# A transformer block with attention and experts on one core: contiguous row copies, a rearranged router tail, and another order of the products in an expert

## The chip, the core and the metric

The kernel runs on one core of a Trainium2 chip. The metric is the device time of one execution in microseconds, as the median of several runs; less is better. Times in the trace count from the start of the profiled span.

## What is computed

One layer of a decoder over 512 tokens of width 1024, all in float32: an RMS norm, dilated attention with 16 heads, and a mixture of experts. Only the last part and the seam ahead of it are touched:

```python
x = x + dilated_attention_mixer(h, ...)
h = rms_norm(x, norm_ffn)
g_logits = h @ w_group + b_group              # 8 groups: the best one is taken
e_logits = h @ w_expert + b_expert            # 64 experts: the best two of that group
gates = p_group * softmax(top two)
for each expert e: y = (silu(xs @ w_gate[e]) * (xs @ w_up[e])) @ w_down[e]     # xs: the tokens that chose e
x = x + gate-weighted sum of y per token
```

w_gate and w_up are 1024x512 per expert, w_down is 512x1024: 2 MiB each, 64 experts, so 6 MiB per expert and 384 MiB in all.

## The kernel before

Five engines run their own programs, written out by hand, and meet at semaphores. SP issues the DMAs, PE multiplies, ACT and DVE move and transform, POOL helps.

**Attention and the router.** Work on attention goes in 32 units (`UNITS`, n = 0 to 31) of two heads and one tile of 128 tokens, with three more turns of the loop (n = 32 to 34) in which the last units drain. Each engine has one loop over n; what a turn does stands in it in a fixed order. Into its last third the products with the output weights (`mix`, added to the residual by DVE in `add_mix`, L1202) and the router of the first three tiles are woven. For a tile, PE turns the residual (`turn_x2`, L708), ACT stores it (`store_x2T`, L1008) and sums its squares (`square_x2`, L1015), PE multiplies it with the router's weights (`route`, L719). The last tile follows behind the loop. DVE finds the candidates of the best group (`candidates`, L1226) and the two best experts (`choose`, L1252), for tiles 0 to 2 together and for tile 3 alone; `then` (L1214) makes each step wait for the one before. PE counts ranks (`ranks`, L773), DVE turns ranks into 0/1 matrices (`find_ranks`, `pick_set`), and PE gathers the token rows for the first four experts with them (`gather_first`, L782): 24 products for tiles 0 to 2, and 8 for tile 3. The rows that it gathers are written by ACT in `rows_for_gather` (L1053), which reads the residual with a step of eight elements, since the weights of an expert hold row 8p+k on partition p.

**The experts.** Experts go in sets of four, each with 32 token slots. For one expert PE does, in `set_pass` (L829): `combine` of a tile with the results of the set before (L822), gate and up (L864), a transpose of the hidden rows (L871), down (L885), and its part of the gather for the set after (L817). The last lines behind the loop add the last set's results to the four tiles.

**The weights' ring.** The ring has eight places of 2 MiB and one extra. SP fills all nine as attention leaves their memory (L519 to L535); the next load, of the fourth expert's gate weights, waits until the first expert's gate product is done:

```python
for n in range(RING + 1, LOADS):
    wait_used(last_held(piece_of(n, True), n), 0)      # gate_psum, up_psum, down_psum
    load(n, 0, first_turn=True)
```

From the third set on a loop uses six places in the same way. SP's program is a single queue: a load that waits holds all later ones.

Of the kernel before, what the change touches and what calls it, by code (L numbers as in the profile page):

```python
# [102 lines left out]
def constants():  # L103
# [9 lines left out]
        slot=np.tile(np.arange(SLOTS), (P, 1)),  # L113
# [5 lines left out]
def trunk(nc, x, x_turned, params, w_pairs, w_gate, w_up, w_down, out):  # L119
    ctx = ExitStack()  # L120
    with ctx:
# [141 lines left out]
        ranked = rview(TILES, EXPERTS)  # L263
# [172 lines left out]
        gate_v = w_gate.rearrange("e (p k) n -> e p (k n)", k=CHUNKS)  # L436
        up_v = w_up.rearrange("e (p k) n -> e p (k n)", k=CHUNKS)
        down_v = w_down
# [122 lines left out]
        def _(pe):  # L561
# [146 lines left out]
            def turn_x2(i, half):  # L708
                pe.wait_ge(mix_done, mix_number(1, i, 1) + 1)
# [72 lines left out]
            def gather_first(tiles):  # L782


                for c in range(CHUNKS):
# [15 lines left out]
            gather_first(range(TILES - 1))  # L801
# [4 lines left out]
            last.then_inc(rank_psum, 1)  # L806
            pe.wait_ge(h2_done, TILES)
# [21 lines left out]
            def set_pass(sets, first_turn):  # L829

                other = (sets + 1) % 2
                for e in range(SET):
# [15 lines left out]
                    if e == 0:  # L848
                        pe.wait_ge(y_done_act, done + 1)
                        pe.wait_ge(y_done_dve, done + 1)  # L850
                        pe.wait_ge(spread_done, sets + 1)
                    for half in range(2):
                        pe.wait_ge(added, done * 2 + (half + 1))
                        combine(e, half, other, to=COMBINE_BANK[half])

                    if first_turn and done == 0:
                        pe.wait_ge(xT_done, SET)
                    for what, n in enumerate((n_gate, n_up)):
                        wait_landed(n)
# [8 lines left out]
                        last.then_inc((gate_psum, up_psum)[what], 1)  # L868

# [19 lines left out]

                    if e == 0:  # L890
                        pe.wait_ge(pick_done, sets + 2)
                    pe.wait_ge(xT_done, done + 3)
                    gather(e, pick[:, other])
# [17 lines left out]
        def _(act):  # L911
# [103 lines left out]
            def square_x2(i):  # L1015
                act.wait_ge(mix_done, mix_number(1, i, 1) + 1)
                if i < TILES - 1:
                    act.wait_ge(logit_psum, i + 1)
                junk = x2T if i < TILES - 1 else h2[:, i]
                fn(junk, resid[:, i, :].rearrange("p (c s) -> p c s", c=CHUNKS),  # L1020
                   ACT.Square, accum_out=ssq2[:, i:i + 1]).then_inc(ssq2_done, 1)

            def root_x2(tiles):
                act.wait_ge(ssq2_done, tiles.stop)
                fn(std2[:, tiles], ssq2[:, tiles], ACT.Sqrt, bias=const("eps"), scale=1.0 / D).then_inc(std2_done, 1)

            for n in range(UNITS + LAG):
# [16 lines left out]
                if n == UNITS - 1:  # L1044
                    store_x2T(2, 1)
                for p in splits_at(n):
                    split_hi(p)
                if n in (27, 30):
                    square_x2((n - 27) // 3)
                if n == UNITS:  # L1050
                    square_x2(2)
                    root_x2(slice(0, TILES - 1))
            def rows_for_gather(t):  # L1053

                fn(h2[:, t], resid[:, t, :].rearrange("p (d k) -> p k d", k=CHUNKS), ACT.Copy,
                   scale=rstd2[:, t:t + 1]).then_inc(h2_done, 1)

            act.wait_ge(rstd2_ready, 1)
            for t in range(TILES - 1):
# [37 lines left out]
        def _(dve):  # L1097
# [154 lines left out]
            def choose(c, tiles):  # L1252
# [4 lines left out]
                then(ve.tensor_tensor(val, is_it, same("first64", tiles, EXPERTS), ALU.mult))  # L1257
                then(ve.tensor_reduce(first[c][:, tiles], val, AX.X, ALU.max))
# [6 lines left out]

            def find_ranks(tiles, part):
# [3 lines left out]
                    ranked[:, tiles], bank[2][:, 0:TILES * EXPERTS].rearrange("p (t e) -> p t e", t=TILES)[:, tiles],  # L1270
# [239 lines left out]
```

## Time and profile before

| | us |
|---|---|
| median of 3 runs | 1214.34 (1214.3 to 1215.54) |
| the profiled execution | 1217.34 |
| its span, first to last instruction | 1215.4 |
| PE busy / DVE / ACT / POOL in the span | 971.1 / 381.1 / 260.5 / 93.1 |
| chain that ended last | DMA 64%, PE 29%, DVE 3%, ACT 2% |

The profile page divides the span into 40 slices of 30.4 us. Its line of bytes moved reads about 428 GB/s in all slices from the eleventh to the one ahead of the last. Ahead of that it reads 227, 209, 1 and 280 in four slices: the ring filling, full, and filling to the end. So a reader finds two stretches: some 300 us of attention and routing, in which PE, ACT and DVE wait for each other, and some 900 us of weight streaming.

### The profile page before, as it was taken

Reading aid. Unit: us, or ns where it says so; the run is one execution under the profiler, and the core shown is the slowest. Engines: PE = TensorE matmul, PEld = TensorE weight load, DVE = VectorE, ACT = ScalarE, POOL = GpSimd, SP = SyncE. Lnnn points to the kernel's source line nnn. Section 1 sums busy time; section 2 is a strip of 40 time slices with the busy share of each in tenths; the row PEclk is TensorE's granted clock in tenths of the full one; section 3 lists DMA queues with packets and bytes.
Section 4 is the critical chain, followed back from the end, with each engine's and each line's share of the span. In section 5 each row is a group of like instructions: output and inputs, shape, how many; then the busy total and the mean of one; then the engine's idle time right before and its main releaser. Section 6 shows DMA issues by size and latency. Waiting matters only on the chain.

```text
span 1215.4 us, 30306 instructions
## 1 busy us (share of the span) xinstructions
PE 971.1 (80%) x13378; PEld 705.7 (58%) x13378; DVE 381.1 (31%) x902; ACT 260.5 (21%) x630; POOL 93.1 (8%) x94
## 2 busy tenths in 40 slices
PE   8999999998988777777777767778677776777777
PEld 7777777776665555555555545555455554455444
DVE  5766446446332212212222222222222222222223
ACT  7445554444111100101010101101110101010100
POOL 0001453441000000000000000000000000000000
PEclk9999999998999989989899998998998999989999
DMA  8322215507999999999999999999999999999996
GB/s 309 104 70 70 71 51 227 209 1 280 429 424 426 427 426 429 428 428 429 428 429 429 428 429 429 428 429 429 429 428 429 429 428 429 429 428 429 429 428 257
DMA packets 36010, 427.33 MB, mean 352 GB/s; under 512 B 3968, under 2 KB 4096, under 8 KB 11008
## 3 DMA queue, kind: packets, MB, share of 16 engines
q1 hardware_dynamic: 35968, 426.73, 83.6%
q8 instruction: 31, 0.51, 0.2%
q14 instruction: 11, 0.09, 0.0%
HBM read 424.62 MB, written 2.10 MB: 351 GB/s over the span
## 4 chain that ended last, share of the span: by engine, by line
DMA 64%; PE 29%; DVE 3%; ACT 2%; issue 1%; SPq 0%; DVEq 0%
DMA ring<-w_up 64%; PE bank L864 7%; PE bank L570 4%; PE bank L572 4%; PE bank L571 4%; PE bank L822 2%; PE bank L649 1%; PE bank L662 1%; PE bank L678 1%; PE bank L817 1%; PE bank L885 1%; PE bank L725 1%; PE bank L787 1%; DVE slot_lo L1109 1%; ACT regions L994 1%
## 5 line engine op out<-in xcount | busy, mean ns | idle before, releaser
L864 PE MATMUL bank<-ring,regions 128*32 128x128 f32 x8192 | 248.8, 274 | 76.1 <-DMA ring<-w_up 74.1
L864 PEld LDWEIGHTS bank<-ring,regions 128*32 128x32 f32 x8192 | 216.3, 110 | 139.9 <-DMA ring<-w_up 89.2
L885 PE MATMUL bank<-ring,regions 128*32 128x256 f32 x2048 | 166.2, 479 | 104.6 <-DMA ring<-w_down 81.4
L885 PEld LDWEIGHTS bank<-ring,regions 128*32 128x32 f32 x2048 | 85.3, 132 | 158.6 <-issue 139.4
L1384 DVE COPY regions<-bank 32x256 f32<-32x256 f32 x128 | 54.3, 424 | 306.7 <-PE bank L885 305.9
L817 PEld LDWEIGHTS bank<-regions 128*128 128x128 f32 x1024 | 126.1, 201 | 35.3 <-issue 35.3
L817 PE MATMUL bank<-regions 128*128 (+1 forms) x1024 | 138.3, 290 | 0.0
L822 PE MATMUL bank<-regions 128*128 (+1 forms) x272 | 127.6, 593 | 0.0
L1082 ACT ACTIVATE regions<-bank 128x128 f32<-128x128 f32 x64 | 17.8, 278 | 505.2 <-PE bank L864 505.2
L1380 DVE TENSOR_TENSOR regions<-regions,bank 128x128 f32<-128x128 f32 x64 | 18.4, 288 | 296.2 <-ACT regions L1082 296.2
L1091 ACT ACTIVATE regions<-bank 32x256 f32<-32x256 f32 x128 | 47.8, 374 | 249.8 <-PE bank L885 249.1
L1366 DVE TENSOR_TENSOR regions<-regions,bank 128x512 f32<-128x512 f32 x136 | 91.7, 685 | 22.0 <-PE bank L822 20.1
L1437 POOL TENSOR_TENSOR regions<-regions 128x512 f32<-128x512 f32 x17 | 17.8, 1048 | 883.0 <-PE bank L876 882.1
L1427 POOL TENSOR_SCALAR regions<-regions,smalls 128x128 f32<-128x128 f32 (+3 forms) x64 | 68.7, 1087 | 166.9 <-DVE smalls L1188 166.9
L570 PE MATMUL bank<-slot_hi,hT_hi 128*128 128x512 f32 x192 | 78.7, 410 | 2.2 <-DVE slot_lo L1121 2.2
L572 PE MATMUL bank<-slot_hi,hT_lo 128*128 128x512 f32 x192 | 75.7, 394 | 0.0
L571 PE MATMUL bank<-slot_lo,hT_hi 128*128 128x512 f32 x192 | 75.6, 394 | 0.0
L822 PEld LDWEIGHTS bank<-regions 128*128 128x128 f32 x272 | 46.7, 191 | 34.0 <-issue 33.9
L871 PE MATMUL bank<-smalls,regions 128*128 128x128 f32 x64 | 21.0, 328 | 46.1 <-DVE regions L1380 46.1
L1360 DVE TENSOR_TENSOR regions<-bank,smalls 128x256 f32<-128x256 f32 x64 | 27.2, 425 | 77.4 <-PE bank L817 77.4
L994 ACT ACTIVATE regions<-regions,smalls 128x128 f32<-128x128 f32 (+3 forms) x64 | 35.5, 555 | 56.8 <-DVE smalls L1182 56.8
L871 PEld LDWEIGHTS bank<-smalls,regions 128*128 128x128 f32 x64 | 8.8, 138 | 63.2 <-DVE regions L1380 63.2
(148 smaller groups left out, 840.0 us busy)
## 6 DMA issues: line engine op xcount, KB each, us to landing
ring<-w_gate SPq DMA_DIRECT2D x64, 2048.0 KB, 25.0
ring<-w_up SPq DMA_DIRECT2D x63, 2048.0 KB, 27.3
ring<-w_down SPq DMA_DIRECT2D x62, 2048.0 KB, 26.2
ring<-w_pairs SPq DMA_DIRECT2D x24, 512.0 KB, 4.3
ring<-w_down SPq DMA_DIRECT2D x4, 1024.0 KB, 7.2
ring<-x_turned SPq DMA_DIRECT2D x8, 256.0 KB, 6.2
ring<-w_pairs SPq DMA_DIRECT2D x8, 256.0 KB, 6.4
regions<-x SPq DMA_DIRECT2D x4, 512.0 KB, 11.5
```

The costliest lines, as they stand in the source:

```text
L570: mm(out, hi, w_hi_c, start=first, stop=False)
L571: mm(out, hi, w_lo_c, start=False, stop=False)
L572: return mm(out, lo, w_hi_c, start=False, stop=final)
L817: last = mm(bank[b][:, c * P:(c + 1) * P], h2[:, t, 2 * part + c, :], picks[:, t, :], start=(t == 0), stop=(t == TILES - 1))
L822: return mm(bank[to][:, :], spread[:, t, :], y_rows[:, b, half * 512:(half + 1) * 512], start=True, stop=True).then_inc(combine_psum, 1)
L864: last = mm(bank[2 + e % 2][SLOTS * j:SLOTS * (j + 1), what * P:(what + 1) * P], xT[:, 0, k, SLOTS * e:SLOTS * (e + 1)], ring[:, piece_at( ...
L885: last = mm(bank[6][SLOTS * q:SLOTS * (q + 1), 0:256], hiddenT[:, SLOTS * j:SLOTS * (j + 1)], ring[:, piece_at(n_down), j * D + q * 256:j ...
L994: fn(prob_of(h)[:, 0:w], prob_of(h)[:, 0:w], ACT.Exp, scale=-1.0, bias=neg_max[:, h:h + 1], accum_out=row_sum[:, h:h + 1]).then_inc(exp_do ...
L1091: last = fn(y_rows[SLOTS * e:SLOTS * (e + 1), b, q * 256:(q + 1) * 256], bank[6][SLOTS * q:SLOTS * (q + 1), 0:256], ACT.Copy)
L1366: return ve.tensor_tensor(part, part, bank[b][:, :], ALU.add)
L1384: last = ve.tensor_copy(y_rows[SLOTS * e:SLOTS * (e + 1), b, q * 256:(q + 1) * 256], bank[6][SLOTS * q:SLOTS * (q + 1), 0:256])
L1427: gp.tensor_scalar(prob_of(h)[:, 0:w], prob_of(h)[:, 0:w], row_inv[:, h:h + 1], None, ALU.mult).then_inc(prob_done, 1)
```

## The change

It does these things:

- The host lays out w_gate, w_up and the norm's gain so that partition p holds row 128k+p; `rows_for_gather` then reads contiguously. The transfers keep their size (16 KiB per partition).
- Attention's end: ACT does the squares and the root of tile 2 one turn earlier (n = 31 instead of 32) and with another scratch place, and the first row copy before the last unit's store; DVE does `candidates` of tiles 0 to 2 right behind tile 2's logits, and splits `choose` in `best` and the rest, with parts of it ahead of the last tile's adds. PE turns the first half of the last tile after the first half's add alone.
- The last tile's choice works with per-partition scalars and fused steps, reads the logits from PSUM without a copy, and `find_ranks` loses a step (slots count from 1).
- PE's first gather stops after 6 of 8 chunks, does the ranks, and goes on.
- In an expert the order is gate, combine, up, gather, transpose, down; DVE's store of the gathered rows stands ahead of its copies of the results.

```diff
-                pe.wait_ge(mix_done, mix_number(1, i, 1) + 1)
+                pe.wait_ge(mix_done, mix_number(1, i, half if i == TILES - 1 else 1) + 1)
...
-            gather_first(range(TILES - 1))
+            gather_first(range(TILES - 1), range(6))
             pe.wait_ge(picked_ready, 2)
             ranks(range(TILES - 1, TILES))
...
             last.then_inc(rank_psum, 1)
+            gather_first(range(TILES - 1), range(6, CHUNKS))
...
-                    if e == 0:
-                        pe.wait_ge(y_done_act, done + 1)
-                        pe.wait_ge(y_done_dve, done + 1)
-                        pe.wait_ge(spread_done, sets + 1)
-                    for half in range(2):
-                        pe.wait_ge(added, done * 2 + (half + 1))
-                        combine(e, half, other, to=COMBINE_BANK[half])
-
-                    if first_turn and done == 0:
-                        pe.wait_ge(xT_done, SET)
                     for what, n in enumerate((n_gate, n_up)):
                         wait_landed(n)
                         for k in range(CHUNKS):
-                            if what == e == 0 and k % 4 == 0 and not (first_turn and done == 0):
-                                pe.wait_ge(xT_moved, sets * 2 + (k // 4 - 1))
+                            if what == e == 0 and k % 4 == 0:
+                                if first_turn and done == 0:
+                                    pe.wait_ge(xT_done, k // 2 + 2)
+                                else:
+                                    pe.wait_ge(xT_moved, sets * 2 + (k // 4 - 1))
...
                         last.then_inc((gate_psum, up_psum)[what], 1)
+                        if what == 0:
+                            if e == 0:
+                                pe.wait_ge(y_done_act, done + 1)
+                                pe.wait_ge(y_done_dve, done + 1)
+                                pe.wait_ge(spread_done, sets + 1)
+                            for half in range(2):
+                                pe.wait_ge(added, done * 2 + (half + 1))
+                                combine(e, half, other, to=COMBINE_BANK[half])
+
+                    if e == 0:
+                        pe.wait_ge(pick_done, sets + 2)
+                    pe.wait_ge(xT_done, done + 3)
+                    gather(e, pick[:, other])
...
-                fn(h2[:, t], resid[:, t, :].rearrange("p (d k) -> p k d", k=CHUNKS), ACT.Copy,
+                fn(h2[:, t], resid[:, t, :].rearrange("p (k d) -> p k d", k=CHUNKS), ACT.Copy,
                    scale=rstd2[:, t:t + 1]).then_inc(h2_done, 1)
...
+            def choose_last():
+
+                t = TILES - 1
+                one = slice(t, t + 1)
+                n, val = cand[:, t], top_val[:, t]
+                for c in range(2):
+                    then(ve.tensor_reduce(top[c][:, one], n, AX.X, ALU.max))
+                    then(ve.scalar_tensor_tensor(val, n, top[c][:, one], const("first64"), ALU.is_equal, ALU.mult))
+                    then(ve.tensor_reduce(first[c][:, one], val, AX.X, ALU.max))
+                    if c == 0:
+                        then(ve.tensor_scalar(chosen[0][:, t], val, first[0][:, one], None, ALU.is_equal))
+                        then(ve.scalar_tensor_tensor(n, chosen[0][:, t], 3 * NEVER, n, ALU.mult, ALU.add))
+                ve.scalar_tensor_tensor(picked[:, t], val, first[1][:, one], chosen[0][:, t], ALU.is_equal, ALU.add
+                                        ).then_inc(picked_ready, 1)
+                ve.tensor_scalar(chosen[1][:, t], val, first[1][:, one], None, ALU.is_equal)
...
                 then(ve.scalar_tensor_tensor(
-                    ranked[:, tiles], bank[2][:, 0:TILES * EXPERTS].rearrange("p (t e) -> p t e", t=TILES)[:, tiles],
+                    rank[:, tiles, 0:EXPERTS],
+                    bank[2][:, 0:TILES * EXPERTS].rearrange("p (t e) -> p t e", t=TILES)[:, tiles],
                     1.0, picked[:, tiles], ALU.add, ALU.mult))
-                then(ve.tensor_scalar(rank[:, tiles, 0:EXPERTS], ranked[:, tiles], -1.0, None, ALU.add))
```

DVE between the attention's end and the last tile's adds, before (L1199 and L1194 drain attention, L1255 to L1261 are `choose`, L1205 the adds, L1263 the picks of tiles 0 to 2):

```order
372 L1199 TENSOR_TENSOR oT_lo_62<-bank,oT_hi_60 128x128
373 L1255 TENSOR_REDUCE regions<-regions 128x3
374 L1256 TENSOR_TENSOR regions<-regions 128x192
375 L1257 TENSOR_TENSOR regions<-regions,smalls 128x192
376 L1258 TENSOR_REDUCE regions<-regions 128x3
377 L1259 TENSOR_TENSOR regions<-regions 128x192
378 L1261 SCALAR_TENSOR_TENSOR regions<-regions 128x192
379 L1312 COPY regions<-smalls 128x32
380 L1205 TENSOR_TENSOR regions<-regions,bank 128x512 x2
```

and now (L1255 to L1257 are `best`, L1262 to L1267 the rest of `choose`, L1205 the adds):

```order
375 L1199 TENSOR_TENSOR oT_lo_62<-bank,oT_hi_60 128x128
376 L1262 TENSOR_REDUCE regions<-regions 128x3
377 L1263 TENSOR_TENSOR regions<-regions 128x192
378 L1265 SCALAR_TENSOR_TENSOR regions<-regions 128x192
379 L1255 TENSOR_REDUCE regions<-regions 128x3
380 L1256 TENSOR_TENSOR regions<-regions 128x192
381 L1257 TENSOR_TENSOR regions<-regions,smalls 128x192
382 L1205 TENSOR_TENSOR regions<-regions,bank 128x512
383 L1356 COPY regions<-smalls 128x32
384 L1205 TENSOR_TENSOR regions<-regions,bank 128x512
385 L1262 TENSOR_REDUCE regions<-regions 128x3
386 L1263 TENSOR_TENSOR regions<-regions 128x192
387 L1267 TENSOR_TENSOR regions<-regions 128x192
```

Half of the second `choose` moved ahead of the adds; three steps are left behind them instead of six.

PE from the first gather to the first expert's down product, before (L787 gather, L777 and L805 ranks, L826 the number of rounds, L822 combine, L864 gate and up, L871 transpose, L885 down, L817 gather for the next set):

```order
962 L787 MATMUL bank<-regions 128x128 x24
963 L777 MATMUL bank<-regions,ones_bf 128x64 x3
964 L777 MATMUL bank<-regions,smalls 128x64
965 L805 MATMUL bank<-regions,ones_bf 128x64 x4
966 L787 MATMUL bank<-regions 128x128 x8
967 L826 TENSOR_LOAD counts_i
968 L826 ISA x2
969 L822 MATMUL bank<-regions 128x512 x2
970 L864 MATMUL bank<-ring,regions 32x128 x64
971 L871 MATMUL bank<-smalls,regions 128x128
972 L885 MATMUL bank<-ring,regions 32x256 x16
973 L817 MATMUL bank<-regions 128x128 x8
```

and now (the same in the same words: L784 gather, L774 and L802 ranks, L824 rounds, L855 gate and up, L820 combine, L815 gather, L875 transpose, L889 down):

```order
962 L784 MATMUL bank<-regions 128x128 x18
963 L774 MATMUL bank<-regions,ones_bf 128x64 x3
964 L774 MATMUL bank<-regions,smalls 128x64
965 L802 MATMUL bank<-regions,ones_bf 128x64 x4
966 L784 MATMUL bank<-regions 128x128 x14
967 L824 TENSOR_LOAD counts_i
968 L824 ISA x2
969 L855 MATMUL bank<-ring,regions 32x128 x32
970 L820 MATMUL bank<-regions 128x512 x2
971 L855 MATMUL bank<-ring,regions 32x128 x32
972 L815 MATMUL bank<-regions 128x128 x8
973 L875 MATMUL bank<-smalls,regions 128x128
974 L889 MATMUL bank<-ring,regions 32x256 x16
```

Of the 24 first products of the gather six come behind the ranks now, the gate product stands ahead of the combine, and the gather ahead of the transpose and of down.

## Rows read from the trace of the kernel before

**Rows 1.** Windows: start:end, length, busy per engine, PEclk, DMA share, GB/s.

```profile
293.80:300.20 6.40, 6.40 (x122) 5.10 (x124) 4.58 (x15) 1.28 (x1) 2.18 (x4) 1.00 0.05 17
300.20:302.00 1.80, 1.08 (x37) 0.81 (x28) 0.29 (x1) 0.28 (x1) 1.05 (x1) 1.00 0.96 209
305.00:1195.00 890.00, 667.44 (x11364) 470.50 (x11362) 202.37 (x422) 98.99 (x271) 15.72 (x15) 0.94 1.01 428
```

**Rows 2.** Timeline of SP: start, us, DMA issued; the first two releases, the second gate.

```profile
299.45 0.33 SPq L491 DMA_DIRECT2D ring<-w_gate  x1
301.20 0.33 SPq L491 DMA_DIRECT2D ring<-w_up  x1
...
310.13 0.33 SPq L491 DMA_DIRECT2D ring<-w_gate  x1
```

**Rows 3.** Timeline at attention's end: start, us, engine, line, operation, [idle before <-releaser].

```profile
268.68 0.22 DVE L1209 COPY smalls<-bank 128x72 f32<-128x72 f32 x1
269.00 1.05 ACT L1020 ACTIVATE smalls<-regions 128x1024 f32<-128x1024 f32 x1
...
272.75 0.17 DVE L1231 RECIPROCAL smalls<-smalls 128x3 f32<-128x3 f32 x1
...
274.56 6.53 ACT L1055 ACTIVATE regions<-regions,smalls 128x1024 f32<-128x1024 f32 x3
...
276.03 0.29 DVE L1199 TENSOR_TENSOR oT_lo<-bank,oT_hi 128x128 fp32r<-128x128 f32 x1
...
276.38 0.50 PE L570 MATMUL bank<-out_hi,oT_hi 128*128 128x512 f32 x1 [0.44 <-DVE oT_lo L1199]
...
278.18 0.36 DVE L1261 SCALAR_TENSOR_TENSOR regions<-regions 128x192 f32<-128x192 f32 x1
...
278.67 1.28 DVE L1205 TENSOR_TENSOR regions<-regions,bank 128x512 f32<-128x512 f32 x2
...
280.00 1.16 PE L715 MATMUL bank<-smalls,regions 128*128 128x128 f32 x8 [1.96 <-DVE regions L1205]
...
281.00 1.06 ACT L1012 ACTIVATE smalls<-bank 128x512 f32<-128x512 f32 x2
...
281.81 0.36 DVE L1263 TENSOR_TENSOR regions<-regions 128x192 bf16<-128x192 f32 x1
```

**Rows 4.** Timeline: the router's product of tile 2 and of tile 3.

```profile
264.37 2.05 PE L725 MATMUL bank<-smalls 128*128 128x128 f32 x16 [0.69 <-ACT smalls L1012]
...
282.60 3.76 PE L725 MATMUL bank<-smalls 128*128 128x128 f32 x16
```

**Rows 5.** Windows: the stretch with a lower granted clock (the third column from the end).

```profile
281.00:287.50 6.50, 5.35 (x30) 5.22 (x30) 3.26 (x11) 3.16 (x7) 0.00 (x0) 0.50 1.04 442
```

**Rows 6.** Timeline of the last tile's choice, the gather and the first expert.

```profile
286.15 6.28 PE L787 MATMUL bank<-regions 128*128 128x128 f32 x48
286.40 0.23 DVE L1209 COPY smalls<-bank 128x72 f32<-128x72 f32 x1 [2.24 <-PE bank L725]
...
291.87 0.22 DVE L1263 TENSOR_TENSOR regions<-regions 128x64 bf16<-128x64 f32 x1
...
293.62 2.02 PE L787 MATMUL bank<-regions 128*128 128x128 f32 x16 [0.96 <-DVE regions L1277]
...
295.55 1.96 PE L822 MATMUL bank<-regions 128*128 128x512 f32 x4
...
297.44 3.70 PE L864 MATMUL bank<-ring,regions 128*32 128x128 f32 x128
```

**Rows 7.** Timeline of the end: the last up and down products, DVE's copies, the last combines.

```profile
1195.96 1.95 PE L864 MATMUL bank<-ring,regions 128*32 128x128 f32 x64 [0.96 <-DMA ring<-w_up]
...
1200.87 1.93 PE L885 MATMUL bank<-ring,regions 128*32 128x256 f32 x32 [1.47 <-issue]
...
1202.86 0.87 DVE L1384 COPY regions<-bank 32x256 f32<-32x256 f32 x2 [4.28 <-PE bank L885]
...
1204.62 7.03 PE L822 MATMUL bank<-regions 128*128 128x512 f32 x16
```

More of the change, by code:

```diff
@@ L780, in ranks, with gather_first @@
                 return last
-            def gather_first(tiles):
-                for c in range(CHUNKS):
+            def gather_first(tiles, chunks=range(CHUNKS)):
+                for c in chunks:
                     for t in tiles:
@@ L888, in set_pass @@
                     last.then_inc(down_psum, 1)
[L890 to L893, printed above, removed]
             for s in range(RING // SET):
@@ L1045, in _ @@
                     store_x2T(2, 1)
+                    square_x2(2)
+                    root_x2(slice(0, TILES - 1))
                 for p in splits_at(n):
@@ L1049, in _ @@
                     square_x2((n - 27) // 3)
[L1050 to L1053, printed above, removed]
-                fn(h2[:, t], resid[:, t, :].rearrange("p (d k) -> p k d", k=CHUNKS), ACT.Copy,
-                   scale=rstd2[:, t:t + 1]).then_inc(h2_done, 1)
-            act.wait_ge(rstd2_ready, 1)
-            for t in range(TILES - 1):
+                if n == UNITS + 1:
+                    act.wait_ge(rstd2_ready, 1)
+                    rows_for_gather(0)
+            for t in range(1, TILES - 1):
                 rows_for_gather(t)
@@ L1302, in _ @@
                     keep_logits(2)
+                    candidates(slice(0, TILES - 1), 0)
+                if n == UNITS + 2:
+                    best(0, slice(0, TILES - 1))
                 if n >= LAG:
@@ L1381, in vector_pass @@
                                      ).then_inc(hidden_done, 1)
-                    dve.wait_ge(down_psum, done + 1)
-                    for q in range(2, 4):
-                        last = ve.tensor_copy(y_rows[SLOTS * e:SLOTS * (e + 1), b, q * 256:(q + 1) * 256],
-                                              bank[6][SLOTS * q:SLOTS * (q + 1), 0:256])
-                    last.then_inc(y_done_dve, 1)
                     dve.wait_ge(gather_psum, done + SET + 1)
@@ L1393, in vector_pass @@
                             ve.tensor_copy(xT[:, 0, chunks, :], xT[:, 1, chunks, :]).then_inc(xT_moved, 1)
+                    dve.wait_ge(down_psum, done + 1)
+                    for q in range(2, 4):
+                        last = ve.tensor_copy(y_rows[SLOTS * e:SLOTS * (e + 1), b, q * 256:(q + 1) * 256],
+                                              bank[6][SLOTS * q:SLOTS * (q + 1), 0:256])
+                    last.then_inc(y_done_dve, 1)
                     if e == 1:
```

55 lines of the change are left out of this document (37 added, 18 removed).

## The prediction

> **What bounds the kernel now.** Read the windows first. From 305 to 1195 us the DMA share is 1.01 at 428 GB/s [rows 1]: an expert's 6 MiB (6.29 MB) take 14.7 us. PE, with data at hand, passes from one gate product to the next in 310.13 - 299.45 = 10.68 us [rows 2]. So the stream of weights is bound by its transfers, and it moves as one block: the time is where the stream begins, plus its bytes, plus what follows the last load.
>
> Ahead of the block stands a hole: from 293.8 to 300.2, 6.4 us, the DMA share is 0.05 [rows 1]. The ring is full, and SP waits until the first gate product is done; it issues at 299.45 [rows 2], data flow 0.75 us later, and for 1.8 us only at 209 GB/s. That ramp loses 1.8 x (1 - 209/428) = 0.9 us. Hole and ramp, 7.3 us, are what an earlier first gate product can win.
>
> Then the chain that leads to 299.45. DVE begins the last tile's adds at 278.67, behind its choice for tiles 0 to 2; the product had itself waited for DVE (at 276.38) [rows 3]. PE turns the tile at 280.00 after 1.96 us of idling, ACT stores it from 281.00, behind three row copies of 6.53 / 3 = 2.18 us, and the first picks end at 281.81 + 0.36 = 282.17 [rows 3]. The router's product takes 3.76 us from 282.60, where tile 2's took 2.05 [rows 4]: the granted clock is 0.50, that is 1.2 GHz, from 281 to 287.5 [rows 5]. The logits reach DVE at 286.40, the last picks end at 292.09, the gather of the last tile follows at 293.62 (2.02 us), the combines (1.9 us), and gate and up together (3.70 us) [rows 6].
>
> Last the end: down ends at 1202.80, DVE's copies at 1203.73, but the last combines start at 1204.62, because a gather for a set that never comes stands between [rows 7].
>
> **The change, part by part.** All times are on the old trace's clock.
>
> *Attention's end.* The candidates of tiles 0 to 2 take 276.03 - 272.75 = 3.28 us. They move up to 268.9, right behind the logits, where DVE had little to do [rows 3]; ACT's square (1.05 us) and root come before that, ahead of a store that PE has not yet fed. DVE's two stores that drain attention then start at 272.2, some 0.3 us late; I count that at nothing, as PE is busy with output products then, and 0.3 us if not. Behind them come three steps (the start of the first choice), the last unit's store at about 274.7 to 275.0 (ACT has done its part when the row copies begin at 274.56; DVE came to it only at 276.03), and six more steps. Six steps behind the adds took 282.17 - 279.95 = 2.2 us, 0.37 each. So the first add starts at 275.0 + 2.2 = 277.2 and the second ends near 278.65, against 279.95 [rows 3].
>
> *The last tile's turn.* PE turns the first half at 277.9, the second at 278.7, 0.58 us each. ACT is free: I price a contiguous row copy at 1.05 us, like the square of the same 128x1024 [rows 3], so that the three end near 277; at the old 2.18 us they would end near 279.6 and delay the router by some 0.5 us. The second half is stored by 279.85. Three steps of the choice are left behind the adds: picks by 279.75, ranks 0.4 us. The router's product starts at 280.15, 2.45 us earlier.
>
> *The clock.* It fell after PE had idled 1.96 us, worked 1.16 and idled again [rows 3, 5]. Now the idle pieces are some 0.5, 0.1 and 0.6 us. I take 2.05 us for the product; the bounds are 2.05 and 3.76 [rows 4]. Logits at 282.2.
>
> *The last tile's choice.* 24 steps took 292.09 - 286.40 = 5.69 us, 0.237 each [rows 6]. Sixteen are left on the path: 3.8 us, if a fused step costs what a plain one does. At 192 elements both took 0.36 us (at 278.18 and 281.81) [rows 3], so I take that. Picks at 286.05.
>
> The Trainium skill (VectorE: DVE Perf Modes, section "Rules for kernel authors") advises against fusing chained DVE operations for speed, because the pipeline drains after each anyway, and tells to cut their number instead. Read as "fusing wins nothing", it would leave the chain at 5.69 us, the release near 293.7 and the time near 1207.9. The trace speaks for its second half: a step costs 0.36 us, fused or not.
>
> *Gather and first gate.* PE meanwhile does 36 of the 48 passes of the first gather; at 2.02 / 16 = 0.126 us each [rows 6] 4.5 us, until 286.7. Ranks and picks took 293.62 - 292.09 = 1.5 us and lose one step of about 0.2; the other 12 passes (1.5 us) cover them, until 288.5. The last tile's 2.02 us end at 290.5, and the gate product, half of 3.70, follows at once instead of behind 1.9 us of combines: done at about 292.4, between 291.9 (passes partly overlapping) and 292.9. PE's load of the number of rounds and DVE's gain multiply can each add some tenths; that is inside the bounds. SP issues about 7 us earlier.
>
> *The stream.* With 0.75 us from issue to data, the fourth expert's weights flow from 293.15. The fill ended at 293.8; its last loads hang on the last output products, which come up to 0.6 us earlier, so 293.2 to 293.8. So the queue does not run dry, and a still earlier release would win nothing: **the fill's end is the next limit.** The hole goes (6.4 us), of the ramp 0 to 0.9 (I take 0.6), and 0 to 0.6 for the earlier fill (0.3): 7.3 us, bounds 6.4 and 7.9. The next releases come later after the first than they did: up stands behind 1.9 us of combines, some 3.8 us behind the first (before: 301.20 - 299.45 = 1.75), and down behind a gather of 2.0 us, some 8.4. A load takes 4.9 us (a third of 14.7), so they are due within 4.9 and 9.8. Nothing is lost; with the cover gone 2 us, once.
>
> *The experts.* The new order costs nothing inside the stream: 10.68 of 14.7 us.
>
> *The end.* The gather moves into the wait for the last load: between the end of up (1197.91) and 1200.87 lie 2.96 us [rows 7], enough for 2.0 us and the transposes, with little to spare. DVE's other work is done by then as well. The combines follow its copies at 1203.8: 0.8 us, bounds 0 and 0.9.
>
> Sum: 7.3 + 0.8 = 8.1 us. The profiled execution took 1217.34 and would take 1209.2; it lies 3.0 above the median of the runs, so the median goes from 1214.34 to **1206.2**.
>
> **The rivals.**
>
> *The clock falls anyway.* Router 1.7 us longer and some 0.7 us on the first passes of the gather: release 294.8, data 295.5, the ramp paid as before: 300.2 - 295.5 = 4.7, with the end 5.5 us: 1208.8. For it: PE still has three short idle pieces just there. Against: in the old trace idle pieces of 0.69 us (at 264.37) [rows 4] and 0.44 us (at 276.38) [rows 3] left it up. The Trainium skill (TensorE: Matmul & The Clock Gate, section "A second HAM failure mode: psum-queue depth-cycling") tells of a kernel whose clock kept falling and rising because of many short idles between groups of products; by that rule this is the outcome. No run shown here has it so. 0.17.
>
> *The last down product is late.* The gather now stands ahead of it. If PE runs the last up or gather product at 1.2 GHz, down starts 2 us late (3.9 if both are): the end then costs 1.2 (3.1) instead of winning 0.8: 1208.2 to 1210.1. For it: 0.94 mean clock in the stream [rows 1], so low stretches are there. Against: the last up product had the full clock's price, 1.95 us, half of 3.70 [rows 6, 7]. 0.10.
>
> *Slower: PE becomes the bound of the stream.* An expert's wait is now one longer piece, and the clock could stay low. This decides once an expert takes PE over 14.7 us, which needs the low clock for (14.7 - 10.68) / 10.68 = 38% of the work. At a low clock throughout it would be 21.4 us, 6.7 too many for each of the 61 experts behind the filled ring: some 400 us. Against: 0.94 means a low clock in 12% of the time, and a PE that is late idles less. 0.02.
>
> *The change doesn't do what it says.* DVE, with more steps ahead of the drain of attention, delays the last products, and the picks come as late as before; then only the gate ahead of the combines (1.9) and some tenths are won: 1212.3. Against: the idle time of DVE between 268.9 and 272.75. 0.04.
>
> **How the numbers follow.** Forecast 0.67, with its own range 1205.0 to 1207.4 from the bounds. The range reaches over the first two rivals, 1204.7 to 1209.8, and leaves out the rest, under 0.15. Faster by over 0.2% (2.4 us, about what a measurement can tell): forecast and first two rivals, 0.94; within 0.2%: the fourth, 0.04; slower 0.02.
>
> **What would show it.** Right: no slice of idle DMA ahead of the stream, SP's first release near 292.4, the router's third product behind the loop at 2.05 us, picks 3.8 us behind the logits, row copies of 1.05 us, the last combines 1 us behind the end of down. Wrong: the clock at 0.50 around the router, a hole of 2 us or more, last picks later than 287, or a period of the stream over 14.7 us per expert.

## The result, and the profile after

The changed kernel took 1210.78 us (median of 7 runs, 1209.82 to 1212.41), the kernel before beside it 1215.54 (7 runs, 1214.04 to 1217.78): a ratio of 0.9955, interval 0.9943 to 0.9968. It is faster by 0.45%, but 1210.78 lies 4.6 us above the forecast and above the range (1204.7 to 1209.8). From profile to profile it went from 1217.34 to 1210.78, that is 6.56 us where the sum said 8.1; the medians lie only 4.76 apart, as four of the seven runs of before took 1215.54 us or less.

Windows of the changed kernel (the last two columns are DMA share and GB/s), against [rows 1]:

```profile
290.00:292.50 2.50, 2.45 (x67) 1.95 (x66) 1.59 (x8) 0.80 (x1) 0.60 (x1) 1.00 1.00 423
292.50:295.00 2.50, 2.50 (x36) 1.26 (x38) 1.38 (x2) 0.00 (x0) 1.57 (x4) 1.00 0.95 275
295.00:300.00 5.00, 4.63 (x85) 3.66 (x81) 0.71 (x2) 0.56 (x2) 1.05 (x1) 1.00 0.99 401
300.00:305.00 5.00, 5.00 (x116) 3.41 (x108) 2.22 (x4) 0.75 (x2) 0.00 (x0) 1.00 1.00 413
305.00:1185.00 880.00, 667.33 (x11190) 482.07 (x11178) 215.99 (x416) 98.67 (x270) 16.10 (x15) 0.93 1.01 428
```

The hole is gone: no window is idle. But a ramp is still there: from 292.5 to 295 the rate is 275 GB/s, which loses 2.5 x (1 - 275/428) = 0.9 us, and the next 10 us lose another 0.5.

Timeline of the same stretch (start, us, engine, line, operation), against [rows 2 to 6]:

```profile
272.77 1.09 PE L675 MATMUL bank<-regions,ring 128*64 128x128 f32 x16
...
274.08 2.18 ACT L1028 ACTIVATE regions<-regions,smalls 128x1024 f32<-128x1024 f32 x2
...
277.57 1.34 PE L712 MATMUL bank<-smalls,regions 128*128 128x128 f32 x8 [0.76 <-DVE regions L1205]
...
279.56 2.03 PE L722 MATMUL bank<-smalls 128*128 128x128 f32 x16
...
281.63 0.29 DVE L1279 SCALAR_TENSOR_TENSOR regions<-bank,smalls 128x72 f32<-128x72 f32 x1 [0.53 <-PE bank L722]
...
282.71 0.95 POOL L1472 MEMSET regions<- 128x1024 f32 x1 [15.44 <-DVE regions L1284]
282.75 0.94 DVE L1286 TENSOR_SCALAR regions<-regions 128x8 f32<-128x8 f32 x1
...
286.19 0.28 DVE L1303 SCALAR_TENSOR_TENSOR regions<-regions 128x64 bf16<-128x64 f32 x1
...
290.20 2.08 PE L855 MATMUL bank<-ring,regions 128*32 128x128 f32 x64
...
292.33 0.33 SPq L488 DMA_DIRECT2D ring<-w_gate  x1
296.13 0.33 SPq L488 DMA_DIRECT2D ring<-w_up  x1
```

The reader is to see three things. The router's product takes 2.03 us: the clock stayed up. The row copies take 1.09 us each. And DVE's step of eight elements (L1286) takes 0.94 us, as long as POOL's clear that began 0.04 us ahead of it; the picks end 4.84 us behind the start of the logits step, not 3.8.

Timeline of the end, against [rows 7]:

```profile
1190.01 1.95 PE L855 MATMUL bank<-ring,regions 128*32 128x128 f32 x64 [1.02 <-DMA ring<-w_up]
1191.90 2.05 PE L815 MATMUL bank<-regions 128*128 x16
...
1194.90 1.93 PE L889 MATMUL bank<-ring,regions 128*32 128x256 f32 x32 [0.40 <-issue]
...
1196.89 0.87 DVE L1431 COPY regions<-bank 32x256 f32<-32x256 f32 x2 [0.82 <-PE bank L889]
...
1198.09 7.13 PE L820 MATMUL bank<-regions 128*128 128x512 f32 x16 [1.26 <-DVE regions L1431]
```

The last combines follow the start of down by 3.19 us, before by 3.75: 0.56 us won of the 0.8.

**One account for all runs.** A change of a microsecond is read badly from medians here, since executions of one kernel spread over 3 to 5 us. So each profile is compared with that of before at the same amount of data moved: the rates of the windows, added up, give the time at which a profile had moved as many bytes. Four pieces add up to the gain at the last combines. *Opening*: how much sooner the last attention unit's 16 products ran (273.25 before, 272.77 in the changed kernel, above), ahead of nearly all that was changed. *Stream's start*: what was gained from there to 400 us, by bytes. *Last down*: from there to the start of the last down product. *End*: from there to the last combines.

| profile | opening | stream's start | last down | end | sum |
|---|---|---|---|---|---|
| changed kernel | +0.48 | +6.24 | -0.75 | +0.56 | +6.53 |
| forecast | 0 | +7.3 | 0 | +0.8 | +8.1 |
| base_f | +0.17 | +2.01 | -0.14 | 0 | +2.04 |
| base_g | -0.44 | +0.18 | -0.78 | -1.63 | -2.67 |
| base_warm | +0.13 | +2.13 | +0.06 | 0 | +2.32 |
| moe_only | -1.58 | +1.14 | -0.81 | +0.55 | -0.70 |
| after_old_moe | -2.38 | +5.16 | -0.17 | -1.64 | +0.97 |
| after_strided | -1.11 | +6.11 | -1.24 | +0.56 | +4.32 |
| after_gather_back | +1.27 | +6.29 | -1.42 | 0 | +6.14 |
| after_short_gather | -0.90 | +6.22 | -0.97 | +0.52 | +4.87 |
| after_up_first | +1.31 | +6.44 | -1.73 | +0.55 | +6.57 |
| after_memset_late | -0.22 | +6.65 | -0.71 | +0.55 | +6.27 |
| after_memset_up | +0.08 | +6.67 | -1.02 | +0.55 | +6.28 |

The opening belongs to the execution, not to the kernel: it arises in the first 24 us, where PE waits 1.6 to 3.5 us for its first weights and its products of 128x512 take 0.39 to 0.46 us on average, more of them or fewer at 1.2 GHz, and it goes from -2.4 to +1.3 us over these profiles.

Six more profiles of the unchanged kernel (base_a to base_e, and base_g, which is in the table) give the scatter of the other pieces: the stream's start goes from -0.2 to +0.2, the last down from +0.1 to -0.8. A difference inside that between two profiles shows nothing.

**What the last down product waits for.** In 17 of the 18 profiles it starts 0.5 to 0.6 us after the last packet of weights has landed; in after_up_first it starts 1.8 us after. So nearly everywhere a late last down is a last load that landed late. It landed at 1200.34 us in before and at 1194.32 in the changed kernel; here are the last whole microseconds in which weights moved, first in before, then in the changed kernel:

```profile
1199.00:1200.00 1.00, 0.40 (x4) 0.16 (x2) 0.00 (x0) 0.84 (x2) 0.35 (x1) 1.00 0.35 147
```

```profile
1193.00:1194.00 1.00, 1.00 (x11) 1.00 (x10) 0.01 (x1) 0.00 (x0) 0.00 (x0) 1.00 0.19 82
```

SP had issued that load 25.3 us (before) and 26.7 us (changed) ahead of its landing, so it was not released late. Why the last data drain later in some executions stays open.

### The profile page after: what moved, and what is told of

Same layout as the page of the kernel before. It is cut to its first block, busy times and chain, and to the rows that moved or that the text cites. A ratio compares the mean times of both kernels' runs of the same rounds, so it can differ in the third digit from the quotient of the medians.

```text
span 1209.0 us, 30299 instructions
## 1 busy us (share of the span) xinstructions
PE 978.3 (81%) x13378; PEld 721.6 (60%) x13378; DVE 398.8 (33%) x894; ACT 256.5 (21%) x630; POOL 93.5 (8%) x94
## 4 chain that ended last, share of the span: by engine, by line
DMA 63%; PE 31%; DVE 2%; ACT 2%; issue 1%; SPq 0%; DVEq 0%
DMA ring<-w_gate 60%; PE bank L855 8%; PE bank L567 4%; PE bank L569 4%; PE bank L568 4%; DMA ring<-w_up 2%; PE bank L820 2%; PE bank L675 1%; PE bank L646 1%; PE bank L659 1%; PE bank L815 1%; PE bank L889 1%; PE bank L722 1%; DVE slot_lo L1109 1%; ACT regions L993 1%
## 5 line engine op out<-in xcount | busy, mean ns | idle before, releaser
L855 PE MATMUL bank<-ring,regions 128*32 128x128 f32 x8192 | 294.9, 304 | 185.0 <-DMA ring<-w_gate 163.8
L855 PEld LDWEIGHTS bank<-ring,regions 128*32 128x32 f32 x8192 | 253.7, 122 | 267.1 <-DMA ring<-w_gate 142.4
L820 PE MATMUL bank<-regions 128*128 (+1 forms) x272 | 148.7, 674 | 1.3 <-DVE regions L1431 1.3
L889 PE MATMUL bank<-ring,regions 128*32 128x256 f32 x2048 | 123.8, 382 | 29.6 <-ACT regions L1084 26.1
L1082 ACT ACTIVATE regions<-bank 128x128 f32<-128x128 f32 x64 | 17.8, 278 | 555.7 <-PE bank L855 555.7
L815 PE MATMUL bank<-regions 128*128 (+1 forms) x1024 | 131.3, 281 | 0.0
L815 PEld LDWEIGHTS bank<-regions 128*128 128x128 f32 x1024 | 119.1, 191 | 12.7 <-issue 12.7
L889 PEld LDWEIGHTS bank<-ring,regions 128*32 128x32 f32 x2048 | 65.9, 109 | 71.5 <-ACT regions L1084 43.5
L820 PEld LDWEIGHTS bank<-regions 128*128 128x128 f32 x272 | 53.2, 218 | 60.4 <-issue 60.4
L567 PEld LDWEIGHTS bank<-slot_hi,hT_hi 128*128 128x128 f32 x192 | 36.4, 190 | 11.9 <-issue 4.5
L1084 ACT ACTIVATE regions<-bank 128x128 f32<-128x128 f32 x64 | 17.8, 278 | 114.1 <-PE bank L875 114.1
```

The lines of the kernel that those rows point to most:

```text
L567: mm(out, hi, w_hi_c, start=first, stop=False)
L815: last = mm(bank[b][:, c * P:(c + 1) * P], h2[:, t, 2 * part + c, :], picks[:, t, :], start=(t == 0), stop=(t == TILES - 1))
L820: return mm(bank[to][:, :], spread[:, t, :], y_rows[:, b, half * 512:(half + 1) * 512], start=True, stop=True).then_inc(combine_psum, 1)
L855: last = mm(bank[2 + e % 2][SLOTS * j:SLOTS * (j + 1), what * P:(what + 1) * P], xT[:, 0, k, SLOTS * e:SLOTS * (e + 1)], ring[:, piece_at( ...
L889: last = mm(bank[6][SLOTS * q:SLOTS * (q + 1), 0:256], hiddenT[:, SLOTS * j:SLOTS * (j + 1)], ring[:, piece_at(n_down), j * D + q * 256:j ...
```

## The experiments

**base_a to base_g: the kernel before, unchanged.** The first three ask whether the 3 us between the profiled execution and the median come from profiling; the other four look for an execution of the lower kind.

> The kernel before, unchanged. Theory C (the clock): its runs differ because TensorE's clock falls around the last tile's router product in some and not in others; with the product at 2.05 us the execution takes 1214.0 to 1214.8 us, with 3.6 to 3.8 us it takes 1217.0 to 1217.8. Theory P (the profiled execution is slower by some 3 us whatever happens in it): about 1217 us with either price of the product.

> The kernel before, unchanged, to catch one of its executions near 1214 us in a profile (the profiles up to now were all between 1217.2 and 1217.7). Theory C: these are executions in which the clock stayed up ahead of the router's last product: that product takes 2.03 us instead of 3.76, and SP's first release comes 2.2 us sooner behind the end of the fill. Rival F: they are executions whose opening was faster (the first loads landed sooner, or the first products ran at the full clock): the product takes 3.76, and tile 2's comes some 3 us sooner than 264.4. An execution near 1217.4 should again show 3.76 and 264.2 to 264.4.

The profiled executions took 1217.26, 1217.61, 1217.34, 1217.46, 1218.49, 1215.30 (base_f) and 1219.99 us. In six of them the router's last product took 3.76 us, also in base_g, the slowest. In base_f it took 2.03; here its timeline and its window, against [rows 2, 4, 5]:

```profile
282.31 2.03 PE L725 MATMUL bank<-smalls 128*128 128x128 f32 x16
...
297.32 0.33 SPq L491 DMA_DIRECT2D ring<-w_gate  x1
```

```profile
281.00:287.50 6.50, 5.36 (x52) 5.39 (x53) 4.86 (x20) 4.95 (x7) 1.48 (x2) 1.00 1.04 441
```

The granted clock is 1.00 where it was 0.50, SP releases 2.1 us sooner, and the opening differs by 0.17 us only. Tile 2's product starts at 264.20 (264.37 in the profile of before), so rival F, a faster opening, is out for this execution. Theory C has its mechanism, but not its time: 1215.30 lies 0.5 us above the 1214.0 to 1214.8 that it gave. So the clock falls in most profiled executions of the kernel before, and stays up in one. Of 17 runs next to base_a three were at 1213.8 to 1214.5 and thirteen at 1217.1 to 1219.2, median 1217.48. Profiled executions lie on both sides of the median of their kernel, from 2.0 us below it (after_gather_back) to 3.2 above (after_old_moe), so profiling has no fixed price of 3 us. In base_g the last down product ran slow as well:

```profile
1201.91 3.12 PE L885 MATMUL bank<-ring,regions 128*32 128x256 f32 x32 [1.46 <-issue]
```

The same product takes 1.93 us in before. That is most of the 1.6 us that base_g loses at the end; after_old_moe does the same below.

**base_warm: the clock alone.** Before, with 36 and 12 small products put into PE's two waits ahead of the router:

```diff
+            pe.wait_ge(masked_done, 2 * UNITS)
+            for _ in range(WARM):
+                mm(bank[3][:, 0:P], ones_bf[:, :], ones_bf[:, :], start=True, stop=True)
             turn_x2(TILES - 1, 0)
             turn_x2(TILES - 1, 1)
             pe.wait_ge(tables_ready, 1)
-            pe.wait_ge(masked_done, 2 * UNITS)
+            for _ in range(WARM // 3):
+                mm(bank[3][:, 0:P], ones_bf[:, :], ones_bf[:, :], start=True, stop=True)
```

> The kernel before, with 36 small extra products in PE's wait for the last tile's adds and 12 in its wait for the first picks; nothing else is changed. Theory C: the clock stays at full, the router's last product takes 2.05 us, and the runs gather at 1213.5 to 1215 us instead of two groups at 1214 and 1217; ratio to the kernel before 0.998 to 0.9995. Theory P: no difference to the kernel before beyond 0.1%, and runs at 1217 remain.

1215.17 us (12 runs, 1213.65 to 1217.35), ratio 0.9987 (0.9976 to 0.9997). The product takes 2.03 us, the first release comes at 297.30: 2.1 us off the stream's start.

```profile
282.27 2.03 PE L725 MATMUL bank<-smalls 128*128 128x128 f32 x16
```

Keeping the clock up is worth 2.0 to 2.3 us, and base_f, one of the lower executions of before, had that already. The runs did not gather at 1213.5 to 1215 us as theory C had it: eight of the twelve lie above, up to 1217.35, so the clock around the router is not all that sets the runs of before apart.

**moe_only and after_old_moe: the two halves of the change.** moe_only is before with the new order in an expert; after_old_moe is the changed kernel with the old one.

```diff
-                        if what == 0:
...
-                                combine(e, half, other, to=COMBINE_BANK[half])
...
+                    for half in range(2):
+                        combine(e, half, other, to=COMBINE_BANK[half])
                     for what, n in enumerate((n_gate, n_up)):
```

> The kernel before with only the new order in the experts. Theory M: first release 1.9 us earlier (297.5 where the clock fell, 295.3 where it did not), the end 0.6 us shorter, 0.4 us lost on the second release: 2.1 us less than the kernel before, 1215.2 us where that runs at 1217.4. Rival N: less than 1 us won.

> The changed kernel with the old order in the experts: combine, gate, up, transpose, down, gather. The first release comes some 1.9 us later, at 294.2 us, so the hole is 1.9 us, the second release is 1.75 us behind the first again, and the last combines start behind the last gather. Theory M (what counts of the new order is the first release and the end): 1210.8 + 1.9 - 0.4 + 0.6 = 1212.9 us, 1212.3 to 1213.5. Rival N (the new order costs time inside the stream): 1212 us or less, and a shorter period of the stream than 29.36 us for two experts.

moe_only: 1216.74 us, ratio 0.9998 (0.9988 to 1.0008): no difference that the runs show. Its first release comes 15.58 us behind the router's start (before 16.85), which wins 1.1 us at the stream's start, but the last down product gives 0.8 back. With the 0.55 at the end that leaves 0.9 us, so theory M's 2.1 is out and rival N holds. after_old_moe: 1213.13 us, ratio 0.9964 (0.9952 to 0.9975): attention's end with the clock gives most of the gain; the release stands 1.5 us later and costs 1.1. Its last down product ran at 1.2 GHz (3.42 us), hence the end of -1.64 in that profile. The median lies in theory M's range, and the period of the stream is the same, so rival N is out here.

**after_strided: the old layout.** In the changed kernel, the old weights' layout and with it the copies with a step of eight:

```diff
-                fn(h2[:, t], resid[:, t, :].rearrange("p (k d) -> p k d", k=CHUNKS), ACT.Copy,
+                fn(h2[:, t], resid[:, t, :].rearrange("p (d k) -> p k d", k=CHUNKS), ACT.Copy,
```

> The changed kernel with the old layout of gate and up weights, so that ACT's row copies read with a stride again. The copy takes 2.18 us instead of 1.09 to 1.15. The two copies behind the first (from 274.08 in the changed kernel) then end 2.2 us later, at about 278.4, and the last tile's store, at 278.26 in the changed kernel, is delayed by 0.1 to 0.5 us; the router's last product and the first release move with it by 0.1 to 0.5 us, relative to the end of attention. The last tile's own copy ends 1 us later, at 283.3, ahead of its use at 286.8: nothing. Sum 0.1 to 0.5 us slower: 1211.0 us. Rival T: the old layout's loads move at another rate; then the period of the stream (29.36 us for two experts) changes, and the time by some us.

1211.77 us, ratio 0.9952 (0.9937 to 0.9966). Timeline of ACT, of this run: the copies end at 280.2 and the last tile's store follows at once, where the changed kernel's ACT had been idle for 2 us.

```profile
275.87 4.41 ACT L1030 ACTIVATE regions<-regions,smalls 128x1024 f32<-128x1024 f32 x2
280.18 1.18 ACT L1013 ACTIVATE smalls<-bank 128x512 f32<-128x512 f32 x2
```

Between the last unit's products and the router lie 7.03 us, in the changed kernel 6.79 (and 6.80 in the six others with its attention): the layout is worth 0.24 us, which shows in no median. The period of the stream stays at 29.4 us for two experts, so rival T is out.

**after_gather_back: the gather behind down again.** The gather's five lines stand behind down, and DVE's store of the rows behind its copies.

```diff
-                    gather(e, pick[:, other])
-
                     pe.wait_ge(hidden_done, done + 1)
...
                     last.then_inc(down_psum, 1)
+                    gather(e, pick[:, other])
```

> The changed kernel, with the gather of the next set behind the down product again. Theory E (the gather in the way of the last combines cost what the rows of before say): the last combines start some 1.8 us behind the end of down, where the changed kernel has 1.3, so 0.5 to 0.8 us later: 1211.4 us. The start of the stream: the first down product is done 2 us sooner, which is early for a load that isn't due, so the loss by 320 stays within 0.3 us of 1.62. Rival L: the gather ahead of down makes the last down product late by as much as it saves behind it; then down starts 0.4 to 0.6 us sooner behind the last data, the combines start at the same time, and the median is within 0.3 us of the changed kernel's.

1213.09 us (7 runs), ratio 0.9970 (0.9956 to 0.9984): slower than the changed kernel's 0.9955 by 1.8 us of 1217.76, though the intervals overlap. In the profile the end gives 0 instead of 0.55, as theory E expected, and the last down is late all the same (-1.42): the gather ahead of down is not what makes it late, and rival L is out. The 1.8 us, as far as they are clear of noise, are more than theory E's 0.5 to 0.8; the rest isn't explained.

**after_short_gather: is PE's gather what the release waits for?** Of the last tile's part of the first gather, six of eight chunks are left out.

```diff
-            gather_first(range(TILES - 1, TILES))
+            gather_first(range(TILES - 1, TILES), (3, 7))
```

> The changed kernel with 6 of the 8 chunks of the last tile left out of the first gather, so that the first four experts lack some rows of tile 3; the first gate product is done some 1.5 us earlier. Theory F (the fill's end is the limit): the release at about 290.8 us wins nothing of its own 1.5 us, but the queue does not run dry, so the start-up loss of 1.0 to 1.4 us goes: 1209.4 to 1209.9 us, and no dip of the DMA rate near 293 us. Rival G (the release is still the limit): the stream starts earlier by the whole 1.5 us.

1211.76 us, ratio 0.9957 (0.9944 to 0.9970); the release comes 12.47 us behind the router's start, 0.30 sooner. Timeline of DVE and PE of this run:

```profile
288.17 2.03 PE L784 MATMUL bank<-regions 128*128 128x128 f32 x16
...
289.86 0.68 DVE L1318 TENSOR_TENSOR regions<-regions 128x512 f32<-128x512 f32 x1
290.45 0.68 DVE L1382 TENSOR_TENSOR regions<-bank,smalls 128x512 f32<-128x512 f32 x1
...
291.28 2.08 PE L855 MATMUL bank<-ring,regions 128*32 128x128 f32 x64 [1.09 <-DVE regions L1382]
```

PE is done 1.1 us early and waits for DVE, which counts the rounds and makes the second set's matrices ahead of the store. Both are within 0.3 us of each other in the changed kernel; a shorter gather alone wins nothing. The release was to come 1.5 us sooner, so this run decides neither theory F nor rival G.

**after_up_first: an earlier second release.** The first expert's combines stand behind up.

```diff
-                        if what == 0:
+                        if what == (1 if first_turn and done == 0 else 0):
```

> The changed kernel, with the combines of the first expert alone behind its up product, so that the second load is released some 1.9 us after the first instead of 3.8. Theory Q (the stream's start loses time because only one load is queued): the loss of the first 20 us of the stream falls from 1.4 us to about 1.0, the time by 0.3 to 0.5 us, to 1210.3 or so. Theory R (the loss is the start-up of transfers after the queue ran dry, whatever comes next): no change beyond 0.2 us.

1211.70 us (7 runs), ratio 0.9955 (0.9940 to 0.9970). The second release comes 1.75 us behind the first instead of 3.80, and the stream's start wins 0.2 us more, half of what theory Q expected and no more than profiles of one kernel differ by. The median doesn't gain. Timeline of PE at the end of this run:

```profile
1183.78 3.64 PE L855 MATMUL bank<-ring,regions 128*32 128x128 f32 x64 [2.91 <-DMA ring<-w_gate]
1187.35 3.16 PE L820 MATMUL bank<-regions 128*128 x4
1190.44 1.95 PE L855 MATMUL bank<-ring,regions 128*32 128x128 f32 x64
1192.32 2.05 PE L815 MATMUL bank<-regions 128*128 x16
...
1194.85 1.93 PE L889 MATMUL bank<-ring,regions 128*32 128x256 f32 x32
```

The last gate product, behind 2.91 us of idling, takes 3.64 us where 1.95 is the price at the full clock; then combines, up, gather and down follow with no idle time ahead of them, and down starts 1.8 us after the last weights have landed. Here PE, not the stream, sets the end.

**after_memset_late and after_memset_up: the clear out of DVE's way.** POOL's clears wait until DVE has counted the rounds; the second kernel has the edit of after_up_first as well.

```diff
-            pool.wait_ge(low_ready, 2)
+            pool.wait_ge(routing_done, 1)
             gp.memset(y_rows[:, 1, :], 0.0).then_inc(y_done_dve, 1)
```

> The changed kernel, where POOL's two clears (MEMSET of 1024 and 512 a partition) wait until DVE has counted the rounds, and no longer for the last tile's distances to the best group. Theory R: in the changed kernel the 0.95 us clear starts 0.04 us ahead of DVE's eight-wide TENSOR_SCALAR with two operations, and that step ends only when the clear does, so 0.7 us of the last tile's choice is a wait for POOL. Then the step takes 0.16 to 0.33 us instead of 0.94, the last picks start 3.8 to 4.1 us behind the logits step (4.56 in the changed kernel), SP's first release comes 12.0 to 12.2 us behind the start of the router's last product (12.77), and some 0.3 to 0.7 us less are lost at the start of the stream (1.62 us by 320): about 1210.3 us where the changed kernel's median is 1210.8. Rival S: the step is slow by itself, for its two operations with a scalar from memory: it stays at 0.9 us, and nothing else moves.

> The same, and the first expert's combines stand behind its up product. If the start-up loss of the stream is one of late releases, first and second (theories R and Q together), the first release comes 12.0 to 12.2 us behind the router's start, the second 1.75 us behind the first, and the loss by 320 is 0.3 to 0.8 us instead of 1.62. The time is then some 1209.6 us, if nothing is lost at the end; where the last products are again bound by PE, as in the run with the first expert's combines behind up alone, 1210.5 to 1211.5.

Timeline of DVE, PE and SP in after_memset_late:

```profile
280.27 2.03 PE L722 MATMUL bank<-smalls 128*128 128x128 f32 x16
...
283.45 0.23 DVE L1286 TENSOR_SCALAR regions<-regions 128x8 f32<-128x8 f32 x1
...
292.33 0.33 SPq L488 DMA_DIRECT2D ring<-w_gate  x1
```

The same step takes 0.23 us, and the release comes 12.06 us behind the router's start instead of 12.77: 0.71 us, all from the clear. At the stream's start 0.41 of it shows, and 0.23 between after_memset_up and after_up_first, with a scatter of 0.2. In before the same pair stood 0.66 us apart, so the step ended with the clear after 0.33 us: the change moved the clear's start and this step together. The Trainium skill (SBUF — State Buffer, section "Who interferes with whom") has it that DVE and GpSimd share a pair of ports under an exclusive lock, that a tensor_scalar can ask for it, and that the one that issues second blocks until the other is done; the trace agrees, 0.94 us beside the clear and 0.23 without it. Rival S, a step that is slow by itself, is out. Timeline of the pair in before:

```profile
287.76 0.95 POOL L1432 MEMSET regions<- 128x1024 f32 x1 [20.01 <-DVE regions L1238]
...
288.42 0.33 DVE L1245 TENSOR_SCALAR regions<-regions 128x8 f32<-128x8 f32 x1
```

The times are 1210.66 us, ratio 0.9948 (0.9932 to 0.9965), and 1211.25 us, ratio 0.9946 (0.9930 to 0.9962). after_memset_late has the lowest median of all, but not one that stands apart from the changed kernel's; after_memset_up gains nothing over it; its last down is late again (-1.02), but starts 0.6 us behind the landing of the last weights, so the slow last gate product (3.21 us) isn't what it waited for.

## Why the prediction was wrong

**The step that failed is the last line of the sum: "it lies 3.0 above the median of the runs, so the median goes from 1214.34 to 1206.2".** It took the 3.0 us for an offset that both kernels have. base_f and base_warm show what most of it is: the fall of the clock around the router, 2.0 to 2.3 us, which the change itself removes and which the sum already held, as the 1.7 us of the router's product and the hole behind it. In the three later comparisons, with 56 runs of before, its medians were 1217.5 to 1217.8: the profiled 1217.34 was an ordinary execution, and the median of three a low one, it seems from executions without the fall. If so, some 2.1 us were counted twice: from 1214.34 the sum still had some 6.0 to give, which makes 1208.3; from the profiled 1217.34 it makes the 1209.2 that the text had a line before. That each of the runs near 1214 had the clock up is not shown, only that the one low execution caught (1215.30) had it, and that forcing it gives runs from 1213.65. The other 0.9 of the 3.0 stays open; openings alone differ by more than that.

**The stream's start was 1.1 us too high (7.3, measured 6.24).** The hole went, and the earlier fill was 0.37 us, for 0.3. The ramp, of which 0.6 us were to be saved, was not: the text let the fill's end hide it, taking data from 293.15 against a fill that ends between 293.2 and 293.8. The release came at 292.33, as forecast for 292.4, but the fill had ended by 292.9, because attention was 0.48 + 0.37 us early. Relative to the router the release was 0.5 us late (12.77, forecast 12.25), and all of that is the clear: without it 12.06. Whether the late second release costs anything isn't shown: an earlier one won 0.2 us in after_up_first and nothing in after_memset_up over after_memset_late. What after_memset_up still lacks, 7.3 - 6.67 = 0.6 us, is as much as the sum took for the ramp, and no run here took the ramp away.

**The end was 1.0 us too high (0.8, measured -0.75 + 0.56).** The combines follow down 0.56 us sooner, not 0.8. The term that the sum put at nothing is the landing of the last weights: it took down to start as far behind the moved stream as before. The last down product is late by 0.7 to 1.7 us in all eight profiles with the gate ahead of the combines; in the nine others with the old order it goes from +0.1 to -0.5, and to -0.8 in base_g. So the new order seems to make it later, but the changed kernel's own -0.75 is no more than an unchanged kernel can show. It is a late landing, not a late PE, in seven of the eight.

In five of the eight the last gate product ran at 1.2 GHz (3.2 to 3.6 us) behind 2.9 us of idling, which is the second rival's mechanism at another product than it named. In four of these down still starts 0.5 to 0.6 us behind the landing, so it cost nothing there; in after_up_first some 1.2 us of the 1.7 are its doing. The last down product itself ran at 1.2 GHz in two of the ten profiles with the old order and in none of the eight with the new, too few to tell.

1.06 + 0.99 - 0.48 (the opening, which no kernel controls) = 1.57 us lie between 8.1 and the 6.53 measured. The other 3.0 us of the miss are the last line's, of which some 2.1 are the clock's. The range had a slip of its own: it was to reach over the first two rivals and ended at 1209.8, but the second one's prices went up to 1210.1.

**What held, step by step.** The router starts 6.79 us behind the last unit's products, forecast 280.15 - 273.25 = 6.90. Its clock stays up, as in every profile of the changed attention, so the first rival is out. Fused steps: 0.22 to 0.29 us for 64 elements, so a little over a plain step's 0.22 to 0.23, and the chain without the clear's 0.7 us is 4.1 us for 3.8. The contiguous copy takes 1.09 us, forecast 1.05, but the strided one would have cost 0.24 us and not 0.5. The period of the stream did not change. The rival in which only the gate's place counts (1212.3) is out too: the attention's part carries most of the gain, and moe_only's 0.9 us show in no median.

## What to carry to other kernels

When a profiled execution lies well above the median, find out what in it is slow before subtracting a gain from the median: if the change removes just that, the faster runs do not have it to give. Price a moved step together with what other engines do at its new time; here two instructions that had stood 0.7 us apart came to lie on each other. A product behind a longer idle piece can come at the low clock (five of eight profiles here); before counting that as a loss, look whether what follows waits for something else anyway, as it did in four of the five. And the last load's landing is a term of its own in a kernel that streams to its end.

## What the runs showed of the hardware

The granted clock in one stretch differed between executions of the same kernel: 0.50 in the profile of before, 1.00 in base_f, with PE's idle pieces ahead of it the same within 0.1 us. An ACT copy of 128x1024 float32 with a step of eight elements takes 2.17 to 2.26 us, contiguous 1.09 to 1.15. An eight-element DVE step took 0.94 us beside a clear by POOL, and 0.23 without. At the end of the stream the rate falls from 428 GB/s to 147 (before) and 82 (changed kernel); the last 0.5 MB of weights took 2.3 to 3.6 us to land, over 18 profiles.
